# Norm scales behind the projections, paired weight chunks from the second stage on, and the first stage's heads routed 1, 1, 2, 2, 2 at a time

## The chip, the cores and the metric

The kernel runs on one core of a Trainium2 chip. The metric is device time in microseconds (us), the median of several executions. All tensors are float32.

## The reference: what is computed

A decoder trunk of two layers on one sequence of 256 tokens and width 1024. In each layer:

```python
h = rmsnorm(x, g_mix)
proj = h @ w_in          # q/k/v of mixers A and B, low-rank parts of C, 3 gates of 1024 columns
mix = sum_i sigmoid(gate_i) * (y_i @ w_branch_i)      # three attention mixers A, B, C
x = x + mix @ w_out
x = x + peer_ffn(rmsnorm(x, g_ffn))
# peer_ffn: q = h @ w_peer_q; top-16 of 128 sub-keys in two halves, per head (8 heads);
# the 16 best of 16*16 pairs -> 16 expert numbers a head, 128 picks a token;
# out = sum over picks of softmax_gate * gelu(peer_u[pick] . h) * peer_v[pick]
```

and a last rmsnorm with `g_final`. rmsnorm divides a row by the root of its mean square and multiplies column by column with the gains g. So (row / rms * g) @ W equals (row * g) @ W / rms: the row's scale may be applied behind the product, the gains may not.

## The kernel before

The work is cut in four stages: s = 0 and 1 are the two tiles of 128 tokens in layer 1, s = 2 and 3 the same in layer 2. Each stage has a first part (norm, all projections, attention; `dense_first`) and a second part (branches, w_out, norm, the PEER query "pq", routing; `dense_second`). Every engine has its own program in this order and they meet at semaphores.

Weights are streamed from HBM anew in every stage by SyncE (SP), 38.7 MB a stage (estimate from the shapes), in pieces of up to 1 MB: a piece is half the depth (4 blocks of 128 rows) of a chunk of up to 512 columns, so that one run in HBM is 2048 bytes at most (1536 for the A chunks "aq", "ak", "av"). They go round in 4 slots of `weights`; in stage 0, and for the first two pieces of stage 1, also in the buffers `rows`, which are free then. A slot is loaded anew when TensorE (PE) has used it. PE makes a chunk with 8 accumulating matmuls into one of two PSUM banks (`proj`), from `hT`, the transposed normalised row. ScalarE (ACT) copies the banks out (`evac`, L519).

The picks: for every pick GpSimd (POOL) issues an indirect DMA (L499) that gathers 128 rows of 4096 bytes, first all 128 of `peer_u`, then all 128 of `peer_v`, into a ring of 12 buffers `rows`. VectorE (DVE) makes a dot product out of each u row with `acc` (`dot_step`, L706), and an add of each v row (`add_step`, L716); of the v rows 40 a stage (32 in the last) go over PE instead (L1344). These "dots" and "adds" of stage s are spread by hand over the next stage's attention: the tables `FILLS` (dots in the first part), `ADDS` and `IN_ROUTE` (adds in the second). In the last stage nothing is left beside them.

`route(s, first, n, adds)` turns scores of n heads into indices, on DVE; `ROUTES` says how many calls of it there are: in stage 0 four with two heads each, and after the second and the third `EARLY` = 8 dots. In the other stages it is two calls with four heads. POOL may gather the picks of a head as soon as its call is done (`index_ready`), and in stage 0 after 8 gathers also waits for the chunk "c" of stage 1, whose weights lie in the ring.

The norm in the first part (`first_norm`) is: DVE mean square, ACT root, DVE reciprocal and one scaling of the row by rms and gains into `hrow` (L778); then PE transposes and ACT copies into `hT`. That of the PEER part is the same with `h2row` (L974), and ACT copies `h2row` into `acc` (PSUM), which the dots read. The gains come as a broadcast to 128 partitions (`gmix`, `gffn`).

## Time and profile before

| | us |
|---|---|
| median of 3 runs | 1865.53 (1865.22 to 1867.32) |
| the profiled execution, its own time | 1866.02 |
| its span, first to last instruction | 1864.1 |
| mean granted clock of TensorE in it | 0.812 |

The profile page gives for each engine the busy time and its share of the span, the span in 40 slices of 46.6 us with the rate of the DMA engines, and the queues. Stage 0 runs from 0 to about 205 us, stage 1 to 648, stage 2 to 1094, stage 3 to 1528; behind it only picks are left. 704.10 MB are moved.

### The profile page before, as it was taken

The page shows a single profiled execution, that of the slowest core. Times are in us where ns is not written, and L with a number is a line of the kernel's source. Part 1 is how long each engine was busy: PE and PEld are TensorE (multiplying, and loading weights), DVE is VectorE, ACT ScalarE, POOL GpSimd, SP SyncE. Part 2 cuts the span into 40 slices and gives each one's busy share as a digit, 9 for nine tenths or more (in the row PEclk, how much of TensorE's full clock was granted, in tenths as well). Part 3 has the DMA queues.
Part 4 walks back from the last instruction along what each step waited for, and adds up shares of the span by engine and source line. Part 5 has one row for each costly group of instructions (what it writes and reads, how often), then busy time and mean ns, then how long its engine had stood idle before and what let it go on. Part 6 is the DMA issues. An engine that isn't in the chain of part 4 may idle for free.

```text
span 1864.1 us, 11094 instructions
## 1 busy us (share of the span) xinstructions
PE 1122.4 (60%) x2766; PEld 502.3 (27%) x2766; DVE 1456.6 (78%) x2792; ACT 247.7 (13%) x553; POOL 981.1 (53%) x1028
## 2 busy tenths in 40 slices
PE   7988744655577676762667756765558740004655
PEld 4443422332232232331332222333324210001111
DVE  1133998998879983689878997399888999998777
ACT  2231111111011001111102100111202110001010
POOL 0000436555556762456555765155655767777774
PEclk9989977887799978886789987978679985556687
DMA  9946799999999999999999999999999999999997
GB/s 332 330 176 206 281 382 403 404 404 407 401 400 408 376 387 402 337 404 407 404 402 406 387 363 400 366 403 403 407 401 373 409 373 399 410 409 409 410 409 316
DMA packets 235890, 704.10 MB, mean 378 GB/s; under 512 B 19681, under 2 KB 38929, under 8 KB 235827
## 3 DMA queue, kind: packets, MB, share of 16 engines
q0 software_dynamic: 147456, 536.94, 73.3%
q1 hardware_dynamic: 88371, 166.46, 24.7%
q8 instruction: 23, 0.38, 0.1%
q14 instruction: 40, 0.33, 0.0%
HBM read 702.00 MB, written 1.32 MB: 377 GB/s over the span
## 4 chain that ended last, share of the span: by engine, by line
DMA 37%; DVE 35%; PE 16%; POOL 5%; issue 5%; ACT 1%; DVEq 0%; SPq 0%; POOLq 0%
DMA rows<-peer_u,index 15%; PE proj L1157 12%; DVE acc L716 10%; DVE rows L706 10%; DMA rows<-peer_v,index 10%; DMA weights<-w_in 8%; POOL rows L499 5%; DMA weights<-w_out 4%; PE proj L1147 2%; DVE gates L1057 1%; DVE gates L1058 1%; DVE gates L1055 1%; PE proj L1139 1%; DVE bestpos L1026 1%; DVE gates L1029 1%
## 5 line engine op out<-in xcount | busy, mean ns | idle before, releaser
L499 POOL DMA_INDIRECT rows<-peer_u,index x512 | 485.9, 949 | 567.9 <-DVE rows L706 284.4
L706 DVE SCALAR_TENSOR_TENSOR rows<-rows,acc 128x1024 f32<-128x1024 f32 x512 | 606.3, 1217 | 56.5 <-DMA rows<-peer_u,index 50.9
L499 POOL DMA_INDIRECT rows<-peer_v,index x512 | 495.0, 967 | 294.2 <-DVE acc L716 150.9
L1157 PE MATMUL proj<-weights,hT 128*128 128x512 f32 (+2 forms) x960 | 501.4, 680 | 92.1 <-DMA weights<-w_in 73.7
L716 DVE SCALAR_TENSOR_TENSOR acc<-rows,coef,acc 128x1024 f32<-128x1024 f32 x352 | 452.8, 1286 | 95.5 <-DMA rows<-peer_v,index 70.9
L1344 PE MATMUL psT<-rows,attention 128*128 128x512 f32 x304 | 187.7, 702 | 312.8 <-ACT attention L519 172.5
L1157 PEld LDWEIGHTS proj<-weights,hT 128*128 128x128 f32 x960 | 210.9, 228 | 352.5 <-issue 224.8
L1344 PE MATMUL psO<-rows,attention 128*128 128x512 f32 x304 | 173.1, 654 | 0.0
L1344 PEld LDWEIGHTS psT<-rows,attention 128*128 128x128 f32 x304 | 49.9, 202 | 445.2 <-DMA rows<-peer_v,index 264.8
L519 ACT ACTIVATE attention<-ident,coef 128x128 f32<-128x128 f32 x152 | 58.0, 399 | 315.1 <-PE psO L1344 310.7
L1278 PE MATMUL psT<-ident,attention 128*128 128x128 f32 x96 | 23.1, 347 | 125.7 <-DVE recip L923 52.1
L1344 PEld LDWEIGHTS psO<-rows,attention 128*128 128x128 f32 x304 | 63.9, 210 | 83.7 <-issue 83.7
L1147 PE MATMUL proj<-weights,mixers 128*128 128x512 f32 x132 | 68.3, 670 | 15.2 <-DVE attention L949 10.6
L1139 PE MATMUL proj<-ident,mixers 128*128 128x128 f32 x140 | 27.3, 327 | 59.5 <-DVE mixers L873 29.8
L604 ACT ACTIVATE attention<-attention,negmax 128x128 f32<-128x128 f32 (+1 forms) x80 | 34.5, 446 | 198.0 <-DVE negmax L897 198.0
L519 ACT ACTIVATE mixers<-proj 128x512 f32<-128x512 f32 (+3 forms) x44 | 23.3, 538 | 254.5 <-PE proj L1157 244.1
L1278 PEld LDWEIGHTS psT<-ident,attention 128*128 128x128 f32 x96 | 12.8, 168 | 150.8 <-DVE recip L923 56.8
L1157 PE MATMUL proj<-rows,hT 128*128 128x512 f32 (+2 forms) x128 | 52.5, 560 | 1.5 <-ACT hT L519 0.8
L1139 PE MATMUL proj<-ident,hrow 128*128 128x128 f32 x64 | 14.3, 381 | 55.4 <-DVE hrow L778 33.1
L706 DVE DVE_READ_ACCUMULATOR rows<-rows,acc 128x1 f32 x512 | 42.0, 82 | 0.0
L1147 PEld LDWEIGHTS proj<-weights,mixers 128*128 128x128 f32 x132 | 27.2, 215 | 54.7 <-issue 46.6
L832 DVE TENSOR_TENSOR gates<-gates,rope 128x96 f32<-128x96 f32 x16 | 3.1, 252 | 49.3 <-ACT gates L519 49.2
(171 smaller groups left out, 857.7 us busy)
## 6 DMA issues: line engine op xcount, KB each, us to landing
weights<-w_in SPq DMA_DIRECT2D x62, 1024.0 KB, 15.7
weights<-w_out SPq DMA_DIRECT2D x16, 1024.0 KB, 20.1
weights<-w_pq SPq DMA_DIRECT2D x16, 1024.0 KB, 21.2
weights<-w_in SPq DMA_DIRECT2D x20, 768.0 KB, 14.3
rows<-w_in SPq DMA_DIRECT2D x10, 1024.0 KB, 14.9
rows<-peer_u,index POOLq DMA_INDIRECT x512, 13.8
rows<-peer_v,index POOLq DMA_INDIRECT x512, 11.7
weights<-w_c SPq DMA_DIRECT2D x8, 768.0 KB, 13.0
```

What stands on the lines that cost most here:

```text
L499: pool.indirect_dma_start(rows[:, slot, :], None, (peer_u, peer_v)[phase], bass.IndirectOffsetOnAxis(ap=index[:, s % 2, k:k + 1], axis=0))\
L519: return nc.scalar.activation(dst, src, ACT.Copy, scale=scale)
L604: last = nc.scalar.activation(probs[:, b, m, 0:nk], logits[:, b, m, 0:nk], ACT.Exp, bias=negmax[:, b, m:m + 1], **acc)
L706: V.scalar_tensor_tensor(out=rows[:, slot, :], in0=rows[:, slot, :], scalar=1.0, in1=acc[:, :], op0=ALU.mult, op1=ALU.mult, accum_out=acts ...
L716: V.scalar_tensor_tensor(out=after, in0=rows[:, slot, :], scalar=coef[:, k:k + 1], in1=before, op0=ALU.mult, op1=ALU.add).then_inc(rows_us ...
L1026: noted(V.max_index(bestpos[:, h, 0:8], best[:, h, 0:8], c))
L1029: noted(V.match_replace(c, best[:, h, 0:8], c, NEG))
L1139: last = nc.tensor.transpose(bank[0:rows_out, j * P:(j + 1) * P], src, ident[:, :])
L1147: last = nc.tensor.matmul(bank[:, 0:width], lhs[c], rhs[c], start=(c == 0), stop=(c == kc - 1))
L1157: last = nc.tensor.matmul(bank[:, 0:width], hT[:, k, :], w[:, c, :], start=(k == 0), stop=(k == KC - 1))
L1278: last = nc.tensor.transpose(psT[:, at:at + P], probs[:, b, m, c * P:(c + 1) * P], ident[:, :])
L1344: last = nc.tensor.matmul(vsum[half][:, :], diags[:, j % DIAGS, :], rows[:, slot, half * BANK:(half + 1) * BANK], start=(j == 0), stop=(j ...
```

## The change

Three edits.

1. Norms. PE transposes the raw row `xs`; the gains, now a column per block of 128 (`gains`, brought by four small DMAs and one transpose at the start), are multiplied in when the transposed halves are copied into `hT`: by DVE (`turned_x`, two multiplications of 128x512), in stage 1's first part by ACT (eight copies of 128x128). The scale 1/rms is `rms` and is applied by ACT's copies behind the projections. `h2row` is gone: DVE writes the normalised row straight into `acc` (`normalised`), in stage 0 ahead of the routing, in the others behind the routing and the sums of the stage before. The two broadcasts of `g_mix` are gone.
2. Weights. From stage 1 on "aq" and "ak", "bq" and "bk", the gate chunks 2 and 3, 4 and 5, and the two of w_out are loaded side by side: a piece has 2 blocks of depth and two chunks' columns, the same bytes as before. PE fills both banks of `proj` from each of 4 pieces.
3. Routing. Stage 0 routes 1, 1, 2, 2 and 2 heads, with 4, 8 and 8 dots behind the second, third and fourth call. Stage 1's `FILLS` has 6 and 14 dots where 8 and 16 stood, so 56 dots stand ahead of its attention as before.

```diff
-    for half in range(2):
-        half_chunk(s, use, name, half, width)
...
+    def chunk_part(s, name, part):
+        uses, width, parts = USES_OF[name], WIDTH_OF[name], parts_of(name)
+        kc = KC // parts
+        w_arrived(s, name, part)
+        w = w_slot(s, name, part, kc, width * len(uses))
+        for i, use in enumerate(uses):
+            bank = proj[bank_of(s, use)] if part else begin(s, use)
+            for c in range(kc):
+                k = part * kc + c
+                last = nc.tensor.matmul(bank[:, 0:width], hT[:, k, :], w[:, c, i * width:(i + 1) * width],
+                                        start=(k == 0), stop=(k == KC - 1))
...
-ROUTES = (4, 2, 2, 2)
-EARLY = 8
-FILLS = ((0, 0, 0, 0, 0), (0, 8, 16, 16, 2), (20, 12, 14, 10, 2), (20, 12, 14, 10, 2))
+ROUTES = ((1, 1, 2, 2, 2), (4, 4), (4, 4), (4, 4))
+EARLY = {1: 4, 2: 8, 4: 8}
+FILLS = ((0, 0, 0, 0, 0), (0, 6, 14, 16, 2), (20, 12, 14, 10, 2), (20, 12, 14, 10, 2))
...
+            sp.dma_start(gainrow[at:at + KC, :], vec[l].rearrange("(c p) -> c p", p=P)).then_inc(gains_in, 16)
...
 +                act.wait_ge(rms_ready.sem, rms_ready.at(s, 1))
                 for i in range(2):
-                    evac(s, PQR0 + 2 * i, rowtmp[:, i, :])
+                    evac(s, PQR0 + 2 * i, rowtmp[:, i, :], scale=rms[:, 1:2])
...
-                act.wait_ge(h2_ready.sem, h2_ready.at(s))
-                copy(acc[:, :], h2row[:, :]).then_inc(h2_copied.sem, 1)
...
                  mean_square(stat[:, 0:1], xs[:, t, :], hrow[:, :], D).then_inc(mean_ready.sem, 1)
+                if s > 1:
+                    turned_x(s, HT0, 0)
                 dve.wait_ge(root_ready.sem, root_ready.at(s, 0))
-                link(V.reciprocal(stat[:, 8:9], stat[:, 4:5]))
-                V.scalar_tensor_tensor(out=hrow[:, :], in0=xs[:, t, :], scalar=stat[:, 8:9], in1=gmix[:, :],
-                                       op0=ALU.mult, op1=ALU.mult).then_inc(h_ready.sem, 1)
+                V.reciprocal(rms[:, 0:1], stat[:, 4:5]).then_inc(rms_ready.sem, 1)
...
+            def turned_x(s, use, j):
...
+                for i in range(2):
+                    b = bank_of(s, use + i)
+                    dve.wait_ge(proj_ready.sem, proj_ready.at(s, use + i))
+                    V.tensor_tensor(hT[:, 4 * i:4 * i + 4, :], proj[b][:, :].rearrange("p (c t) -> p c t", c=4),
+                                    gains[:, l, j, 4 * i:4 * i + 4].unsqueeze(2).to_broadcast([P, 4, P]), ALU.mult)\
+                        .then_inc(proj_free[b], 1)
...
 -                pe.wait_ge(h2_ready.sem, h2_ready.at(s))
-                for i in range(2):
-                    transposes(s, H2T0 + i, [h2row[:, c * P:(c + 1) * P] for c in range(4 * i, 4 * i + 4)])
+                for i in range(2):
+                    evacuated(s, WO0 + i)
+                    transposes(s, H2T0 + i, [xs[:, s % TILES, c * P:(c + 1) * P] for c in range(4 * i, 4 * i + 4)])
```

VectorE in stage 0, between the sum with w_out's product and the first routing call. Before (`hrow` is the first norm's row, `h2row` the PEER norm's, L778 and L974 their scalings, L999 the first step of a routing call):

```order
L965 TENSOR_TENSOR xs<-proj,xs 128x512 x2
L700 SCALAR_TENSOR_TENSOR hrow,stat<-xs 128x1024
L973 RECIPROCAL stat<-stat 128x1
L974 SCALAR_TENSOR_TENSOR h2row<-xs,stat,gffn 128x1024
L700 SCALAR_TENSOR_TENSOR hrow,stat<-xs 128x1024
L777 RECIPROCAL stat<-stat 128x1
L778 SCALAR_TENSOR_TENSOR hrow<-xs,stat,gmix 128x1024
L999 MAX tops<-sc 128x8 x2
```

and after the change (L1010 is the sum, L822 `turned_x`, L1039 `normalised`, L1052 the first step of a routing call):

```order
L1010 TENSOR_TENSOR xs<-proj,xs 128x512 x2
L822 TENSOR_TENSOR hT<-proj,gains 128x512 x2
L730 SCALAR_TENSOR_TENSOR hrow,stat<-xs 128x1024
L1017 RECIPROCAL rms<-stat 128x1
L1039 SCALAR_TENSOR_TENSOR acc<-xs,rms,gffn 128x1024
L730 SCALAR_TENSOR_TENSOR hrow,stat<-xs 128x1024
L812 RECIPROCAL rms<-stat 128x1
L1052 MAX tops<-sc 128x8 x2
```

What PE waits for, the copy into `hT`, now stands right behind the sum; mean, root and scaling stand behind it.

SyncE's weight loads in stage 2, the part ahead of the attention. Before (blocks of depth x columns, so 4x384 is 1536 bytes in one run):

```order
L421 DMA weights<-w_in 128x4x416 x2
L421 DMA weights<-w_in 128x4x384 x6
L421 DMA weights<-w_in 128x4x512 x6
L388 DMA gffn<-g_ffn 128x1024
L389 DMA keys<-keysT 128x1024
```

and after:

```order
L445 DMA weights<-w_in 128x4x416 x2
L445 DMA weights<-w_in 128x2x768 x4
L445 DMA weights<-w_in 128x4x384 x2
L445 DMA weights<-w_in 128x2x1024 x4
L445 DMA weights<-w_in 128x4x512 x2
L412 DMA gffn<-g_ffn 128x1024
L413 DMA keys<-keysT 128x1024
```

As many pieces with as many bytes, but those of "aq"/"ak" and "bq"/"bk" come in runs of 3072 and 4096 bytes.

## Rows read from the trace of the kernel before

**Rows 1.** Page, part 2: what the DMA engines moved in each of 40 slices.

```profile
GB/s 332 330 176 206 281 382 403 404 404 407 401 400 408 376 387 402 337 404 407 404 402 406 387 363 400 366 403 403 407 401 373 409 373 399 410 409 409 410 409 316
```

**Rows 2.** Stretches: us, busy by engine (xinstructions), PEclk, DMA share, GB/s.

```profile
120.00:140.00 20.00, 15.42 (x44) 8.27 (x44) 3.73 (x12) 7.88 (x11) 0.00 (x0) 0.74 0.00 1
190.00:205.00 15.00, 12.84 (x58) 7.47 (x57) 14.29 (x57) 3.72 (x6) 3.18 (x4) 1.00 0.44 138
690.00:740.00 50.00, 34.07 (x61) 14.26 (x62) 22.32 (x44) 2.74 (x6) 16.52 (x18) 0.80 1.03 402
740.00:760.00 20.00, 14.52 (x35) 6.99 (x35) 0.78 (x3) 4.15 (x8) 0.00 (x0) 0.83 0.94 335
760.00:780.00 20.00, 16.25 (x48) 7.19 (x46) 19.47 (x39) 4.45 (x12) 12.12 (x13) 0.91 0.86 315
1640.00:1690.00 50.00, 0.00 (x0) 0.00 (x0) 47.11 (x77) 0.00 (x0) 37.81 (x41) 0.50 1.03 410
```

**Rows 3.** The chain that ended last, start of the kernel: start, us, what.

```profile
1.65 6.93 DMA gmix<-g_mix
...
12.91 1.73 PE proj L1157 x2
```

**Rows 4.** Timeline of SyncE's queue: the first weight loads.

```profile
2.13 4.99 SPq L421 DMA_DIRECT2D weights<-w_in  x4
```

**Rows 5.** The tile weights, the first load: issue to landing.

```profile
DMA to landing us min/median/max: 8.6/8.6/8.6
```

**Rows 6.** Timeline of PE: w_out's and pq's chunks in stage 0.

```profile
149.87 0.66 PE L1139 MATMUL proj<-ident,hrow 128*128 128x128 f32 x4 [1.08 <-DVE hrow L953]
151.26 13.97 PE L1157 MATMUL proj<-weights,hT 128*128 128x512 f32 x32 [0.73 <-issue]
169.27 1.18 PE L1139 MATMUL proj<-ident,h2row 128*128 128x128 f32 x8 [4.04 <-DVE h2row L974]
171.18 9.98 PE L1157 MATMUL proj<-weights,hT 128*128 128x512 f32 x16 [0.73 <-ACT hT L519]
```

**Rows 7.** Timeline of DVE in stage 0: sum, two heads routed, last index.

```profile
118.46 0.42 DVE L896 TENSOR_TENSOR attention<-acc,bias 128x256 f32<-128x256 f32 x1
...
165.34 0.69 DVE L965 TENSOR_TENSOR xs<-proj,xs 128x512 f32<-128x512 f32 x1 [6.18 <-PE proj L1157]
...
184.40 0.50 DVE L999 MAX8 tops<-sc 128x8 f32<-128x128 f32 x2 [11.62 <-PE sc L1332]
...
187.18 0.48 DVE L999 MAX8 tops<-sc 128x8 f32<-128x128 f32 x2
...
200.43 0.19 DVE L1063 TENSOR_TENSOR index<-gates 128x32 uint32<-128x32 f32 x1
...
267.34 0.19 DVE L1063 TENSOR_TENSOR index<-gates 128x32 uint32<-128x32 f32 x1
```

**Rows 8.** The chain, eight dots of stage 0 (a dot has two rows).

```profile
216.93 9.21 DVE rows L706 x16
```

**Rows 9.** Page, part 3: the queue of the gathers and SyncE's: packets, MB, share of 16 engines.

```profile
q0 software_dynamic: 147456, 536.94, 73.3%
q1 hardware_dynamic: 88371, 166.46, 24.7%
```

**Rows 10.** Timeline of PE in stage 1: mixer C's norm is transposed.

```profile
278.14 0.90 PE L1139 MATMUL proj<-ident,mixers 128*128 128x128 f32 x3 [17.01 <-DVE mixers L820]
```

**Rows 11.** Timeline of DVE, stage 1 to 2: last sum, first dot.

```profile
647.78 0.68 DVE L748 TENSOR_TENSOR xs<-psO,xs 128x512 f32<-128x512 f32 x1
...
651.89 1.22 DVE L706 SCALAR_TENSOR_TENSOR rows<-rows,acc 128x1024 f32<-128x1024 f32 x1
```

**Rows 12.** Timeline of DVE behind stage 3's sums.

```profile
1532.38 0.29 DVE L1070 TENSOR_REDUCE gsum<-pickw 128x8 f32<-128x128 f32 x1 [2.78 <-ACT pickw L633]
```

**Rows 13.** DVE's waits (us, times, longest), 440 to 650 us; below, 565 to 648.

```profile
DVE acc L716 <- DMA rows<-peer_v,index: 15.7, 12, 3.2
...
DVE acc L716 <- DMA rows<-peer_v,index: 1.6, 1, 1.6
```

More of the change, by code:

```diff
@@ L190, in trunk @@
         hT = sb("hT", [P, KC, P])
-        h2row = sb("h2row", [P, D])
+        rms = sb("rms", [P, 2])
         stat = sb("stat", [P, 16])
@@ L406, in load_half @@
-            def load_half(s, name, half):
-                n = s * NW + W_AT[name, half]
-                if (name, half) in W_KEPT and s % TILES:
-                    return
-                old = W_OLD[n]
-                if old is not None:
-                    (was, part), t = W_PIECES[old % NW], old // NW
+                    w, at = {"gate": (w_in, COL_GATE), "gates": (w_in, COL_GATE), "wo": (w_out, 0), "pq": (w_pq, 0)}[kind]
+                    at += i * BANK
+                n = WIDTH_OF[name] * len(USES_OF[name])
@@ L540, in dense_first @@
                     root(s, 0, 1)
-                for i in range(2):
-                    evac(s, HT0 + i, hT[:, 4 * i:4 * i + 4, :])
-                evac(s, PC, crow)
+                if s == 1:
+                    for i in range(2):
+                        b = bank_of(s, HT0 + i)
+                        act.wait_ge(proj_ready.sem, proj_ready.at(s, HT0 + i))
+                        for c in range(4):
+                            last = copy(hT[:, 4 * i + c, :], proj[b][:, c * P:(c + 1) * P], gains[:, 0, 0, 4 * i + c:4 * i + c + 1])
+                        last.then_inc(proj_free[b], 1)
+                norm = rms[:, 0:1]
+                act.wait_ge(rms_ready.sem, rms_ready.at(s, 0))
+                evac(s, PC, crow, scale=norm)
                 if s == 0:
                     tables()
-                evac(s, AQR, rowtmp[:, 0, 0:A_HEADS * HD])
-                evac(s, AKR, rowtmp[:, 1, 0:A_HEADS * HD])
+                evac(s, AQR, rowtmp[:, 0, 0:A_HEADS * HD], scale=norm)
+                evac(s, AKR, rowtmp[:, 1, 0:A_HEADS * HD], scale=norm)
                 evac(s, AQT, qTA[:, :, :], scale=HD ** -0.5)
-                evac(s, AV, vA[:, t, :])
+                evac(s, AV, vA[:, t, :], scale=norm)
                 if s == 0:
@@ L566, in dense_first @@
                 evac(s, CT, cT[:, :, :])
-                evac(s, G0, gates[:, 0:BANK])
+                evac(s, G0, gates[:, 0:BANK], scale=norm)
                 for i in range(2):
@@ L576, in dense_first @@
                         .then_inc(proj_free[b], 1)
-                evac(s, G1, gates[:, BANK:2 * BANK])
+                evac(s, G1, gates[:, BANK:2 * BANK], scale=norm)
                 for i, (h0, h1) in enumerate(((0, 4), (4, 6))):
@@ L586, in dense_first @@
                         exps(s, i, nk)
-                    if i in GATE_HALVES and GATE_HALVES.index(i) % 2 == 1:
-                        g = 2 + GATE_HALVES.index(i) // 2
-                        evac(s, GATES[g], gates[:, g * BANK:(g + 1) * BANK])
+                    if i in GATE_PARTS:
+                        for g in gates_done(s, GATE_PARTS.index(i)):
+                            evac(s, GATES[g], gates[:, g * BANK:(g + 1) * BANK], scale=norm)
                     if 0 <= i - 1 < GROUPS:
@@ L1020, in route @@
                 for h0 in range(first, first + n, 2):
-                    two = [(h, cand[:, h * 256:(h + 1) * 256]) for h in (h0, h0 + 1)]
+                    two = [(h, cand[:, h * 256:(h + 1) * 256]) for h in range(h0, min(h0 + 2, first + n))]
                     for h, c in two:
@@ L1170, in turned, with gate_part @@
                 transposes(s, use, [rowtmp[:, b, j * P:(j + 1) * P] for j in range(blocks)])
-            def gate_half(s, i):
-                g, second = divmod(i, 2)
-                half_chunk(s, GATES[g + 2], ("gate", g + 2), second, BANK)
+            def gate_part(s, i):
+                if s == 0:
+                    g, part = divmod(i, 2)
+                    chunk_part(s, ("gate", 2 + g), part)
+                else:
+                    pair, part = divmod(i, 4)
+                    chunk_part(s, ("gates", 2 + 2 * pair), part)
             def dense_first(s):
```

277 lines of the change are left out of this document (152 added, 125 removed).

## Prediction

> **What bounds the kernel.** First the page's line of GB/s [rows 1]: it says what the transfers did. From the seventh slice on the DMA engines move 400 to 410 GB/s in most slices; 704.10 MB at 410 would be 1717 us. So the kernel is bound by its transfers, except where they are missing. They are missing in three kinds of place. The largest is stage 0: nothing can be gathered before the first heads are routed, and the slices 3 to 5 have 176, 206 and 281. The table of stretches makes it exact [rows 2]: 1 GB/s at 120 to 140 us, when all weight slots are full, and 138 at 190 to 205. The second kind is a hole as each attention begins (335 and 315 at 740 to 780 us), where the ring and the slots are both full. The third is a short stretch as a stage ends. In stage 0 PE sets the pace, for it is busy nearly without a gap from 12.91 us on [rows 3]; then the chain goes over w_out's product, the second norm, pq and the routing on DVE up to the last index at 267 us [rows 6, 7]. What shortens this chain brings all later transfers forward. What is moved in a saturated stretch is worth nothing unless there are fewer bytes or they go faster.
>
> **The change part by part.** The sum is made against the profiled execution, 1866.02 us, of which 1864.1 are its span; it lies 0.5 above the median of 1865.53.
>
> *Start.* The row waited for the broadcast of the gains, issued at 1.65 and landed 6.93 later, then scaling, transposes, copies; the first product came at 12.91 [rows 3]. Now PE needs only x, the identity and four small gain loads. Those are issued 0.48 us apart (1.65 for the broadcast, 2.13 for the next [rows 3, 4]), so the last goes out at 3.1; if it lands after half of the broadcast's 6.93 (it has 4 KB), at about 6.5, transposes and two multiplications of 0.69 [rows 7] would put the first product at 9.5. But the first weights are issued 3 x 0.48 = 1.4 later too, and land 8.6 after their issue [rows 4, 5]: 12.1, less 1.3 for the 0.52 MB of the broadcast that no longer goes ahead of them at some 400 GB/s. That is 10.8. I take **-2.1** (bounds -0.8 and -3.4).
>
> *Second norm in stage 0.* The sum with w_out's second half starts at 165.34, pq's product at 171.18 [rows 6, 7]: 5.84 us. Now: sum 0.69; four transposes, half of 1.18; two multiplications of 0.69, of which the first runs beside the second half's transposes. With hand-overs that ends at 167.6: **-3.6** (to -3.0 if the transposes go at the slow rate). Mean, root, the write into `acc` and stage 1's mean take about 5 us and are hidden by pq's 7; if they were not, the scale `rms` would hold ACT's first copy.
>
> *Clock.* pq's 16 matmuls took 9.98, w_out's 32 took 13.97, so 16 are 6.99 [rows 6]. Ahead of the slow ones PE had idled for 4.04 us; ahead of the fast ones stood transposes too, with idle times of 1.08 and 0.73. The new gap is like the second. So I take the upper clock for pq: **-3.0** (bounds 0 and -3.0). The Trainium skill ("TensorE: Matmul & The Clock Gate", PE-mode transpose) speaks against it: it says that the upper clock does not come on for transposes. By that rule this term would be 0 and the sum 3.0 higher; no row here shows it, for w_out's matmuls ran fast right behind transposes.
>
> *Routing.* A call with two heads takes 184.40 to 200.62, 16.2 us; the part per head is 2.78 [rows 7]. A call with one head halves the wide operations but not the hand-overs: 128x512 is 0.69, 128x256 is 0.42 [rows 7]. Seven of these save about 2, the five steps of the best-of-256 search some 2, the head part 2.8: about 9.4 (bounds: half a call, 8.1, and 16.2 - 2.8 = 13.4). Two such calls cost 18.8 for 16.2: +2.6. Four more dots stand between the calls, 4.6 us by eight in 9.21 [rows 8], but they are work done sooner. So the last index comes at 267.5 - 8.7 + 2.6 + 4.6 = 266.0 with 20 dots done, not 16. In equal work stage 0 is **-6.1**. The transfers agree: the gathers start at about 185 (200.6 - 8.7 - 6.8) and not 201, into a stretch with 138 GB/s. Behind 8 of them POOL waits for stage 1's "c", which comes some 7 us earlier as well (ACT's eight copies take part of the 8.7 back). Behind 265 us the transfers are saturated again and carry the lead on. The norm of mixer C, for which PE idles, comes behind 6 dots, not 8, with the same 56 ahead of attention, so nothing is added.
>
> *Wide runs.* In stages 1 to 3 the paired chunks are 19.9 MB each by their shapes, 59.8 MB. The nearest rows: a stretch with mostly weights moves 402, one with gathers of 4096 bytes alone 410 [rows 2]. 59.8 MB take 148.7 or 145.8 us: **-2.9**. Lower bound 0, if the difference is not the run's length. Upper bound from the queues [rows 9]: 83.4 ns of an engine for a packet of 1884 bytes, 148.3 ns for 3641, so 13.8 ns for any packet; 3 x 5120 packets fewer on 16 engines are 13 us. I stay near the first, since the second mixes in many tiny packets.
>
> *Broadcast of stage 2.* 0.52 MB fewer in a saturated stretch: **-1.3**. That of stage 0 is counted above; that of `g_final` only moves.
>
> *Stage ends.* Into stage 2 and 3 the first dot followed the sum's start by 4.1 us [rows 11]. Now 0.68 + 1.28 (`acc`) + 1.23 (mean) + 2 x 0.69 + 0.2: 4.8, so dots start 0.8 later with the hand-overs, while PE gets `hT` sooner, since it no longer waits for mean, root and scaling, and its weights fill the hole. I take 0 (-1.5 to +1.6 for both). Behind stage 3 DVE waited 2.78 for an exponential that stood behind ACT's copy into `acc` [rows 12]; now the exponential is done before, and DVE writes `acc` in 1.28: **-1.5**.
>
> *Second norm in stages 1 to 3.* pq no longer stands behind the mean, 4 adds and the scaling, some 9 us, but routing there begins behind 10 adds, which wait for rows, and the pieces loaded sooner are the same four. DVE is held about 2.8 us longer behind w_out (two multiplications and the transposes it waits for) and saves 1.4 of scaling. That lies where it waits for v rows (15.7 us in all), and these waits are over by 565 us [rows 13], so they absorb it. Without this cover it would be +1.4 a stage, 4.2 in all. PE's two banks end together, which costs it one ACT copy, 0.6, at each pair, beside waits for weights.
>
> Sum: -6.1 - 2.9 - 1.3 - 1.5 = -11.8, so 1854.2; I say **1854**, with 1849 to 1859 as the likeliest case's own range.
>
> **The rivals.**
> 1. *The wide runs are worth more.* By the packet price above, or because weights in packets of 4 KB get a larger share beside the gathers, so that PE is ready sooner and the hole at 740 to 780 us closes. The hole holds (404 - 335) x 20 + (404 - 315) x 20 over 404 = 7.8 us [rows 2], and stage 3 has one like it. Half of both gives 1846, the packet price 1844. Against it: the last weights ahead of attention land when all bytes have, whoever goes first.
> 2. *The lead of stage 0 is lost.* 16 rows gathered early are 8.4 MB, 21 us of all DMA engines, ahead of stage 1's weights; PE had idled 17.01 us before mixer C's norm [rows 10]. If attention is then held by weights and not by dots, only the other terms stay: 1860.
> 3. *The clock falls over the transposes.* Then pq runs at half rate again, 3.0 us: 1857. The rule of the Trainium skill above ("TensorE: Matmul & The Clock Gate", PE-mode transpose) would have it so.
> 4. *Slower.* Wider weight packets take turns with row packets of the same size in the second parts of stages 1 to 3, so w_out and the gates hold up the v rows. DVE has almost no slack behind 565 us [rows 13] and could not make it good. It decides from 4 us a stage (12 in all); with 5 it would be 1869. Against it: the bytes are the same, and the weights all arrive before 565.
> 5. *Nothing measurable*, because stage 0's gain is eaten by 2.8 and 0.8 us on DVE in each stage and wide runs give none: 1863 to 1867.
>
> **Chances.** Forecast 0.50, rival 1 0.16, rival 2 0.14, rival 3 0.09, rival 4 0.05, rival 5 0.06. A difference under 0.2% (3.7 us) can hardly be told from none. Rivals 1 to 3 are all faster than 1862, so faster 0.88, same 0.07, slower 0.05. The range reaches from the half-closed holes to the lost lead with a little more: 1843 to 1862.
>
> **What would show it.** The first product at about 11 us, the first index near 185, the last index near 266, and pq's 16 matmuls in stage 0 in 7.0. More than 281 GB/s in the fifth slice. A stretch of weights alone at 408 or so instead of 402. The first dot into stage 2 some 5 us behind the sum's start. I am wrong if stage 1's attention does not start 5 to 7 us sooner, or if DVE waits longer for v rows than before.

## The result, and the profile after it

| | before | changed |
|---|---|---|
| median | 1866.42 us (1865.22 to 1869.95, 4 runs) | 1843.45 us (1842.92 to 1843.89, 4 runs) |
| span of the profiled execution | 1864.1 | 1841.5 |

The ratio is 0.9874, with a 95% interval of 0.9857 to 0.9891. The kernel is 23.0 us faster; 12 were forecast. The sign held and so did several terms; the term of the wide runs was far too small.

The page's line of GB/s, of the changed kernel, and its two queues of transfers (packets, MB, share of 16 engines), beside [rows 1] and [rows 9]:

```profile
GB/s 332 315 191 216 363 311 399 409 405 407 405 405 397 376 380 403 407 407 407 407 403 408 383 365 404 404 409 405 408 404 408 399 364 410 409 410 410 409 410 307
...
q0 software_dynamic: 147456, 536.94, 74.1%
q1 hardware_dynamic: 72787, 165.43, 24.4%
```

The gathers are the same packets; SyncE's queue has 15,584 packets fewer for nearly the same bytes. The 337 GB/s of the 17th slice and the 366 of the 26th are gone: 407 and 404.

Where the time went is seen best in a table of moments, read from both timelines (us from the start of the span, one execution of each kernel; "attention" is reached with the 57th dot of the picks of the stage before it).

| moment | before | changed | difference |
|---|---|---|---|
| last index of stage 0 (16 dots done; 20) | 267.5 | 268.7 | +1.2 |
| attention of stage 1 | 325.1 | 320.0 | -5.1 |
| first dot of stage 1's picks | 651.9 | 647.2 | -4.7 |
| attention of stage 2 | 773.8 | 756.6 | -17.2 |
| first dot of stage 2's picks | 1098.3 | 1083.7 | -14.5 |
| attention of stage 3 | 1214.8 | 1190.3 | -24.6 |
| first dot of stage 3's picks | 1533.3 | 1508.9 | -24.3 |
| last add | 1855.3 | 1832.8 | -22.5 |

Stage 0 gave 4.7 us, read at the first dot of stage 1's picks (6.1 forecast). The gain then comes in two jumps, 12.5 us between the first dot of stage 1's picks and stage 2's attention, 10.1 at the same place in the next stage. Some of each is given back behind attention.

At this place the kernel before had a hole. Stretches of before (columns as in [rows 2]):

```profile
745.00:750.00 5.00, 2.13 (x3) 1.10 (x4) 0.05 (x1) 0.00 (x0) 0.00 (x0) 0.70 1.04 387
750.00:755.00 5.00, 5.00 (x8) 1.99 (x8) 0.00 (x0) 0.00 (x0) 0.00 (x0) 0.62 0.86 317
755.00:760.00 5.00, 5.00 (x16) 2.78 (x15) 0.00 (x0) 1.09 (x3) 0.00 (x0) 1.00 0.84 236
760.00:765.00 5.00, 5.00 (x13) 2.12 (x12) 4.50 (x11) 1.43 (x5) 1.60 (x2) 1.00 0.58 202
765.00:770.00 5.00, 4.60 (x18) 2.18 (x17) 5.00 (x11) 1.46 (x3) 2.96 (x4) 1.00 0.81 275
```

The same view of the changed kernel, coarser, since it is even, answers to the rows of 740 to 780 in [rows 2]:

```profile
740.00:760.00 20.00, 14.44 (x49) 6.66 (x48) 16.75 (x33) 4.62 (x12) 10.96 (x12) 1.00 1.03 406
760.00:780.00 20.00, 7.83 (x17) 3.07 (x15) 14.93 (x32) 1.77 (x5) 10.08 (x12) 0.74 1.03 409
```

From 750 to 760 us PE is busy in all of its time, while DVE and POOL do nothing and the transfers fade: the ring has its 12 rows, the slots are full, and everybody waits for PE's chain. (From 742.7 to 747.87 us it is PE that waits for weights.) DVE's timeline of before shows that the wait doesn't begin at attention but behind the 46th of the 56 dots, for ACT, whose copies come in PE's order (`pickw` is the softmax of the picks, L832 the rotation of mixer C's queries, which PE makes late):

```profile
722.18 1.22 DVE L706 SCALAR_TENSOR_TENSOR rows<-rows,acc 128x1024 f32<-128x1024 f32 x1 [0.79 <-DMA rows<-peer_u,index]
...
744.20 0.29 DVE L1070 TENSOR_REDUCE gsum<-pickw 128x8 f32<-128x128 f32 x1 [20.79 <-ACT pickw L633]
...
760.46 0.76 DVE L832 TENSOR_TENSOR gates<-gates,rope 128x96 f32<-128x96 f32 x4 [15.41 <-ACT gates L519]
...
761.60 1.21 DVE L706 SCALAR_TENSOR_TENSOR rows<-rows,acc 128x1024 f32<-128x1024 f32 x1
```

and of the changed kernel:

```profile
726.75 1.22 DVE L736 SCALAR_TENSOR_TENSOR rows<-rows,acc 128x1024 f32<-128x1024 f32 x1 [0.73 <-DMA rows<-peer_u,index]
...
727.90 0.28 DVE L1123 TENSOR_REDUCE gsum<-pickw 128x8 f32<-128x128 f32 x1
...
740.85 0.77 DVE L877 TENSOR_TENSOR gates<-gates,rope 128x96 f32<-128x96 f32 x4 [12.11 <-ACT gates L547]
...
742.00 1.22 DVE L736 SCALAR_TENSOR_TENSOR rows<-rows,acc 128x1024 f32<-128x1024 f32 x1
```

DVE stood still for 37 us (723.4 to 760.5, but for three small operations) and now for 12. Twelve `rows` buffers are 6.3 MB; at the 260 GB/s that the gathers get there (queues, below) the ring takes 24 us to fill (an estimate), so it bridges a wait of 12 us and not one of 37.

PE's chain is ready 20 us sooner (740.85 for 760.46). The two versions without and with wide runs (norms alone; norms and wide, both described below) split this:

```profile
748.86 0.76 DVE L875 TENSOR_TENSOR gates<-gates,rope 128x96 f32<-128x96 f32 x4 [13.75 <-ACT gates L545]
```

```profile
737.01 0.77 DVE L877 TENSOR_TENSOR gates<-gates,rope 128x96 f32<-128x96 f32 x4 [11.19 <-ACT gates L547]
```

So 11.6 us come with the norms edit, of which 9.0 are the earlier start of the stage (first dot at 642.9 for 651.9), and 11.9 with the wide runs; the routing edit takes some back. Why wide runs bring PE's chain forward is shown by the queues between 690 and 720 us (packets, MB, share of 16 engines). Before:

```profile
q0 software_dynamic: 2140, 7.80, 66.0%
q1 hardware_dynamic: 2138, 4.24, 37.4%
```

Changed:

```profile
q0 software_dynamic: 1933, 7.04, 59.5%
q1 hardware_dynamic: 1930, 5.09, 43.5%
```

Both times the two queues moved as many packets, within 3 (some 300 of each 4000 are short ones, under 512 bytes). That is what turns between the queues packet by packet give, and with turns a queue's share of the bytes goes by the length of its packets: with runs of 2048 bytes against rows of 4096 the weights had 141 GB/s (4.24 MB in 30 us), with some runs of 4096 among them 170. The Trainium skill states the same ("DMA: Bandwidth & Descriptors", Queues, rings and completion order: an engine goes round the queues that have work, one whole packet from each).
In stage 0, PE's timeline of the changed kernel, against [rows 3, 6]:

```profile
8.20 3.11 PE L1212 MATMUL proj<-weights,hT 128*128 128x416 f32 x4 [1.05 <-DMA weights<-w_in]
...
70.81 7.13 PE L1212 MATMUL proj<-rows,hT 128*128 128x512 f32 x16 [1.84 <-DMA rows<-w_in]
...
150.96 13.97 PE L1212 MATMUL proj<-weights,hT 128*128 128x512 f32 x32 [0.73 <-issue]
164.77 0.60 PE L1191 MATMUL proj<-ident,xs 128*128 128x128 f32 x4
165.88 0.63 PE L1191 MATMUL proj<-ident,xs 128*128 128x128 f32 x4 [0.51 <-DVE xs L1010]
167.33 7.10 PE L1212 MATMUL proj<-weights,hT 128*128 128x512 f32 x16 [0.83 <-DVE hT L822]
```

The first product starts 4.7 us sooner, w_out's 0.3 in this execution; pq's starts 3.9 sooner and takes 7.10, not 9.98.

### The profile page after: what moved, and what is told of

It is laid out like the page before. It is cut to its first block, busy times and chain, and to the rows that moved or that the text cites. A ratio compares the mean times of both kernels' runs of the same rounds, so it can differ in the third digit from the quotient of the medians.

```text
span 1841.5 us, 11113 instructions
## 1 busy us (share of the span) xinstructions
PE 1112.7 (60%) x2767; PEld 497.7 (27%) x2767; DVE 1463.1 (79%) x2817; ACT 241.8 (13%) x541; POOL 979.1 (53%) x1028
## 4 chain that ended last, share of the span: by engine, by line
DMA 41%; DVE 35%; PE 12%; issue 6%; POOL 5%; ACT 1%; DVEq 0%; SPq 0%; POOLq 0%; ACTq 0%
DMA rows<-peer_u,index 17%; DMA rows<-peer_v,index 15%; DVE acc L746 12%; DMA weights<-w_in 8%; PE proj L1212 8%; DVE rows L736 7%; POOL rows L525 5%; PE proj L1199 1%; DVE gates L1110 1%; DVE gates L1111 1%; DVE gates L1108 1%; DMA rows<-w_in 1%; DVE topi L1055 1%; DVE topi L1062 1%; DVE bestpos L1079 1%
## 5 line engine op out<-in xcount | busy, mean ns | idle before, releaser
L1212 PE MATMUL proj<-weights,hT 128*128 128x512 f32 (+2 forms) x960 | 477.6, 653 | 79.7 <-DMA weights<-w_in 67.0
L1212 PEld LDWEIGHTS proj<-weights,hT 128*128 128x128 f32 x960 | 203.2, 219 | 326.0 <-issue 212.6
L1199 PE MATMUL proj<-weights,mixers 128*128 128x512 f32 x132 | 73.0, 709 | 13.5 <-DVE attention L994 10.6
L1342 PEld LDWEIGHTS psT<-ident,attention 128*128 128x128 f32 x96 | 13.5, 176 | 161.8 <-DVE recip L968 57.5
L547 ACT ACTIVATE mixers<-proj,rms 128x512 f32<-128x512 f32 (+2 forms) x28 | 18.1, 646 | 194.2 <-PE proj L1212 194.2
L1191 PEld LDWEIGHTS proj<-ident,mixers 128*128 128x128 f32 x140 | 19.4, 165 | 86.5 <-DVE mixers L918 30.7
## 6 DMA issues: line engine op xcount, KB each, us to landing
weights<-w_pq SPq DMA_DIRECT2D x16, 1024.0 KB, 15.8
```

Source lines behind the costliest of these rows:

```text
L547: return nc.scalar.activation(dst, src, ACT.Copy, scale=scale)
L1191: last = nc.tensor.transpose(bank[0:rows_out, j * P:(j + 1) * P], src, ident[:, :])
L1199: last = nc.tensor.matmul(bank[:, 0:width], lhs[c], rhs[c], start=(c == 0), stop=(c == kc - 1))
L1212: last = nc.tensor.matmul(bank[:, 0:width], hT[:, k, :], w[:, c, i * width:(i + 1) * width], start=(k == 0), stop=(k == KC - 1))
L1342: last = nc.tensor.transpose(psT[:, at:at + P], probs[:, b, m, c * P:(c + 1) * P], ident[:, :])
```

## The experiments

All ratios are against runs of the kernel before on the same chip (medians 1866.83, 1867.03 and 1867.42 us in the three groups, four kernels each). In the tables of moments, a difference is to the profiled execution of the kernel before.

### The three edits apart

The norms edit (with the broadcasts) alone; both other edits undone:

```diff
-ROUTES = ((1, 1, 2, 2, 2), (4, 4), (4, 4), (4, 4))
-EARLY = {1: 4, 2: 8, 4: 8}
-FILLS = ((0, 0, 0, 0, 0), (0, 6, 14, 16, 2), ...
+ROUTES = ((2, 2, 2, 2), (4, 4), (4, 4), (4, 4))
+EARLY = {2: 8, 4: 8}
+FILLS = ((0, 0, 0, 0, 0), (0, 8, 16, 16, 2), ...
-DOUBLE = ([("c", (PC,), C_WIDTH), ("aqk", (AQR, AKR), 384), ...
+DOUBLE = ([("c", (PC,), C_WIDTH), ("aq", (AQR,), 384), ("ak", (AKR,), 384), ...
```

> The changed kernel with single chunks in all stages and the old routing of stage 0: the norms' edit alone. Three theories of where the 23 us come from. A (shares): packets of the weights' queue and of the gathers' queue take turns, so packets of 4 KB give the weights a larger share; PE reaches attention in stages 2 and 3 while rows still flow, and the hole there closes. B (packet price): every packet costs some ns, saved evenly wherever wide runs are loaded, 7.5 us by the trace. C (norms): the hole closes because hT comes sooner, whatever the packets. A and B expect 6 to 9 us under the kernel before (pq in stage 0 sooner and at the upper clock, and the end), the hole at some 750 us as deep as before. C expects 15 us or more.

The norms and the routing edit, narrow runs (the lower half of that diff alone):

> The changed kernel with single chunks in all stages: norms and routing, no wide runs. A expects 6 to 10 us under the kernel before and the holes ahead of attention in stages 2 and 3 back in full (about 8 us each). B expects 15 us (23 less 7.5). C expects 20 us or more.

The norms and the wide runs, old routing (the upper half alone):

> The changed kernel with the old routing of stage 0 (2, 2, 2, 2 heads, 8 and 8 dots, FILLS of before). The forecast gave routing as +2.6 on the chain for work done sooner, net gain about 2 with 2 dots fewer ahead of mixer C's norm. All theories expect nearly the changed kernel's time, 0 to 3 us more than it, so 20 to 23 us under the kernel before.

The changed kernel, with each wide piece brought by two DMAs of half its columns. So the order of the work is that of the changed kernel and the packets are those of before:

```diff
-                sp.dma_start(w_slot(s, name, part, src.shape[1], src.shape[2]), src).then_inc(w_in_sem[W_SLOT[n]], 16)
+                dst = w_slot(s, name, part, src.shape[1], src.shape[2])
+                pieces = 1 if name in BRANCHES else len(USES_OF[name])
+                cols = src.shape[2] // pieces
+                for i in range(pieces):
+                    at = slice(i * cols, (i + 1) * cols)
+                    sp.dma_start(dst[:, :, at], src[:, :, at]).then_inc(w_in_sem[W_SLOT[n]], 16)
```

> The changed kernel with each wide piece loaded by two DMAs of half the columns: the same pieces, the same order on PE, but runs of 1536 and 2048 bytes. A expects the time of the version with single chunks, 13 to 16 us more than the changed kernel, with the holes back. B expects 7.5 us more, without a hole. If the order on PE (two banks filled together) were what helps, it stays at the changed kernel's time.

| kernel | us (range) | ratio | attention of stage 1, 2, 3 | last add |
|---|---|---|---|---|
| norms | 1854.25 (1851.29 to 1856.7) | 0.9932 [0.9919, 0.9945] | -8.4, -11.6, -11.5 | -11.3 |
| norms, routing | 1859.24 (1858.27 to 1859.66) | 0.9961 [0.9948, 0.9973] | -6.0, -9.1, -5.9 | -6.6 |
| norms, wide | 1839.59 (1838.38 to 1843.11) | 0.986 [0.9846, 0.9875] | -8.5, -19.5, -29.1 | -26.3 |
| all three | 1843.45 (1842.92 to 1843.89) | 0.9874 [0.9857, 0.9891] | -5.1, -17.2, -24.6 | -22.5 |
| all three, wide pieces split | 1859.15 (1856.5 to 1863.45) | 0.9964 [0.9951, 0.9976] | | |

Three things follow. The norms edit is worth 12.6 us (1866.83 - 1854.25). The wide runs are worth 14.7 (1854.25 - 1839.59) or 15.8 (1859.24 - 1843.45), and all of it is the packets' length, for with the wide pieces split the time is that of narrow ones (1859.15 to 1859.24). The split kernel brings these chunks with twice as many DMAs as the narrow one, in runs of the same length, so the number of DMAs costs nothing either. The routing edit *costs* 5.0 us with narrow runs and 3.9 with wide ones; without it the kernel is faster than the changed one. Each interval is some 2.5 us to either side, so a difference of two versions is known to 3 or 4 us.

Of the theories, A (shares) had the second and the fourth (7.6 us under the kernel before, for 6 to 10; 15.7 us for the split, for 13 to 16). For the norms alone no theory had the 12.6 us: A and B expected 6 to 9, C 15 or more. For the norms with wide runs all expected 0 to 3 us more than the changed kernel, and it was 3.9 less.

The moments also say where wide runs pay. Against the norms kernel, the one with norms and wide runs is 0.2 us later at the first dot of stage 1's picks (643.06 for 642.85), 6.1 sooner at that of stage 2's (1079.66 for 1085.79) and 15 sooner at the end: nothing in stage 1, where DVE is the bound up to attention and no hole stands, and all in stages 2 and 3.

The price of the routing is on DVE. Last index of stage 0, norms alone (first row) and the changed kernel (second):

```profile
258.65 0.19 DVE L1114 TENSOR_TENSOR index<-gates 128x32 uint32<-128x32 f32 x1
```

```profile
268.52 0.19 DVE L1116 TENSOR_TENSOR index<-gates 128x32 uint32<-128x32 f32 x1
```

With routing and norms alone the same row ends at 266.6, against 258.8: 7.8 later, of which 4.6 are the four more dots. So two calls for one head cost 3.2 us more than one for two heads. The first index came 6.3 us earlier (185.4 for 191.7) and the transfers with it, but DVE sets the pace up to stage 1's attention, with the same 56 dots ahead of it: attention comes 2.4 us later (-6.0 for -8.4), the first dot of stage 1's picks 3.0.

### Which wide pieces count

Only "aq"/"ak" and "bq"/"bk" in pairs, the pieces ahead of attention:

```diff
-           (("gates", 2), (G2, G3), BANK), (("gates", 4), (G4, G5), BANK)]
+          + [(("gate", g), (GATES[g],), BANK) for g in range(2, 6)]
-          + [("wo2", (WO0, WO0 + 1), BANK)] + ...
+          + [(("wo", i), (WO0 + i,), BANK) for i in range(2)] + ...
```

> The changed kernel, but in stages 1 to 3 only aq/ak and bq/bk are loaded in pairs (runs of 3072 and 4096 bytes, ahead of attention); the gate pairs and w_out go back to runs of 2048. Narrow throughout was 15.7 us slower than the changed kernel. Theory A (long weight packets take a larger share beside the gathers, so TensorE gets its weights sooner and the hole ahead of attention closes): nearly all of it is kept, 1844 to 1848, and the first dot behind attention's start in stage 1 (dot 56) and stage 2 comes as in the changed kernel, within 3 us. Theory B (each long packet saves the same time, wherever it stands): in proportion of the pieces, 16 of 40 a stage, so some 6 of the 15.7 us are kept: 1853.

Only the gates and w_out in pairs:

```diff
-DOUBLE = ([("c", (PC,), C_WIDTH), ("aqk", (AQR, AKR), 384), ("av", (AV,), 384), ("bqk", (BQR, BKR), BANK),
+DOUBLE = ([("c", (PC,), C_WIDTH), ("aq", (AQR,), 384), ("ak", (AKR,), 384), ("av", (AV,), 384),
+           ("bq", (BQR,), BANK), ("bk", (BKR,), BANK),
```

> The changed kernel, but in stages 1 to 3 only the gate pairs and w_out are loaded in pairs; aq, ak, bq, bk go back to runs of 1536 and 2048 bytes. Theory A (share beside the gathers ahead of attention): the hole at 745 to 780 us is back, little is kept, 1855 to 1859. Theory B (each long packet saves the same): 24 of 40 pieces, some 9 of the 15.7 us are kept: 1850.

Ahead alone: 1847.97 us (1845.18 to 1848.54), ratio 0.9893 [0.9879, 0.9907]. Behind alone: 1854.44 (1850.8 to 1856.53), 0.9927 [0.9915, 0.994]. Of the 15.8 us the pieces ahead keep 11.3 (1859.24 - 1847.97) and those behind 4.8, together 16.1, so the two add up within the noise. Theory A's ranges were nearly right (1847.97 for 1844 to 1848, 1854.44 for 1855 to 1859), theory B's not (1853 and 1850). The pieces ahead are 2048 of the 5120 packets saved a stage and are worth more than twice what those behind are worth, and yet the ones behind are worth more than a little. Stretches of the first kernel:

```profile
740.00:760.00 20.00, 14.58 (x43) 6.75 (x44) 16.05 (x31) 3.66 (x9) 11.09 (x12) 0.91 1.04 401
760.00:780.00 20.00, 10.25 (x29) 4.53 (x28) 17.47 (x39) 2.78 (x7) 12.37 (x14) 0.79 1.03 401
```

and of the second:

```profile
740.00:760.00 20.00, 20.00 (x48) 9.09 (x46) 8.06 (x19) 2.77 (x8) 3.42 (x4) 0.87 0.86 309
```

Wide pieces ahead close the hole; wide ones behind leave it. Behind 760 us both this first kernel and the changed one are saturated, with 401 GB/s where the gates come in runs of 2048 bytes and 409 where they come in 4096: this is the time of the packets themselves. The mean of the trace's records of single weight packets gives it: 86.5 ns for 2048 bytes (between 690 and 710 us, before) and 163.4 ns for 4096 (between 690 and 720 us, changed), so two short ones take some 9.5 ns more than a long one. For 3072 packets fewer in each of three stages that makes 3 x 3072 x 9.5 / 16 = 5.5 us of all engines (an estimate); 4.8 was measured, though stage 1 gains nothing, so the agreement is not a proof.

### The hole without the packets

If the hole is a wait of DVE with a full ring, it can be filled in the narrow kernel too, by dots. The first try put four more ahead of attention:

```diff
-FILLS = (..., (20, 12, 14, 10, 2), (20, 12, 14, 10, 2))
+FILLS = (..., (20, 12, 14, 14, 2), (20, 12, 14, 14, 2))
```

> Norms edit alone (old routing, narrow weight runs; measured 1854.3), and in stages 2 and 3 four more dots stand ahead of attention, 60 and not 56. The bytes and packets are the same. Theory A (transfers stand still because the ring is full while TensorE still waits for weights): the four more gathers (2.1 MB, some 5 us) fill a part of the hole in each of two stages, so 4 to 9 us faster: 1845 to 1850, and 745 to 780 us shows more GB/s. Theory B (only packets' own time matters, the hole is paid back elsewhere): 1854, no change.

> Norms and wide runs with the old routing (measured 1839.6), and 60 dots ahead of attention in stages 2 and 3. Theory A: there is no hole left to fill, so no gain, 1839 to 1842 (a little slower if attention starts later and its vector work crowds the end). Theory B: 1839.6. If both this and the narrow one gain by the same amount, the hole ahead of attention is not what the wide runs closed.

Narrow: 1855.41 us (1851.59 to 1858.93), 0.9937 [0.9923, 0.9951], no gain, where 4 to 9 us were expected. Wide: 1841.95 (1840.68 to 1842.31), 0.9862 [0.9848, 0.9877], 2 us above the one without, in the expected range and within the noise. The miss was one of place: the fourth number of `FILLS` is spent behind the rotation, and the rotation is what DVE waits for. The second try moves ten dots ahead of it, with the same 56 in all:

```diff
-FILLS = (..., (20, 12, 14, 10, 2), (20, 12, 14, 10, 2))
+FILLS = (..., (20, 12, 24, 0, 2), (20, 12, 24, 0, 2))
```

> Norms edit alone, narrow weight runs, old routing (measured 1854.3). In stages 2 and 3 ten dots are moved from behind the rotation of mixer C's queries to ahead of it: 20, 12, 24, 0, with 56 ahead of attention as before. The trace of the run with 60 dots shows why that one gained nothing: VectorE stands still from 717 to 751 us behind the 46th dot, for it waits for mixer C's queries from TensorE, and the four more dots stood behind this wait. Theory A (the hole is this wait: ring full, slots full, while TensorE is behind with its weights): the ten dots run in the wait, the slices from 745 to 765 us fill, 3 to 8 us faster than 1854.3. Theory B (only the packets' own time counts): no change, 1854. Theory D (weights come later as the gathers go on taking two thirds of the engines, so the hole only moves): also no change, but the stretch without transfers stands some 10 to 20 us later.

> Norms and wide runs, old routing (measured 1839.6), with the same ten dots moved ahead of the rotation in stages 2 and 3. VectorE waits only from 725 to 738 us there and the ring bridges it, so there is no hole to fill. Theory A: no gain, 1839 to 1843. Theory B: 1839.6.

Narrow: 1848.37 us (1846.64 to 1850.17), 0.9903 [0.9887, 0.9918], 5.9 us faster than without. Wide: 1839.93 (1839.0 to 1841.67), 0.9856 [0.984, 0.9871], no gain. The norms kernel, a stretch in the hole of stage 2, then the whole neighbourhood of the holes of stages 2 and 3:

```profile
745.00:755.00 10.00, 10.00 (x28) 4.81 (x28) 6.11 (x15) 2.61 (x7) 2.82 (x3) 1.00 0.76 256
735.00:780.00 45.00, 35.74 (x86) 16.22 (x86) 30.86 (x65) 7.48 (x19) 20.68 (x23) 0.78 0.96 354
1160.00:1230.00 70.00, 49.82 (x130) 22.86 (x129) 39.67 (x81) 12.65 (x26) 26.67 (x28) 0.85 0.99 373
```

and of the same with ten dots moved:

```profile
745.00:755.00 10.00, 9.81 (x27) 4.50 (x25) 1.19 (x6) 2.61 (x7) 0.00 (x0) 1.00 1.04 402
770.00:775.00 5.00, 2.93 (x7) 0.95 (x5) 5.00 (x9) 0.00 (x0) 3.74 (x4) 1.00 0.59 186
735.00:780.00 45.00, 29.45 (x76) 13.05 (x76) 16.37 (x39) 6.41 (x16) 10.17 (x11) 0.86 0.97 366
1160.00:1230.00 70.00, 49.68 (x129) 22.54 (x130) 38.84 (x79) 12.77 (x26) 24.67 (x26) 0.84 1.02 392
```

In stage 2 the hole is filled at its place, but most of it comes back at 765 to 775 us, where DVE now waits 16 us for PE's first scores: while the ring goes on, the weights keep their small share and arrive later. So in stage 2 theory D holds, as far as one execution of each shows: the first dot of stage 2's picks comes at 1085.76 us, for 1085.79 without the move. In stage 3 more of the hole is gone (392 GB/s for 373), and there the time is gained: 1513.87 for 1519.90 at the first dot of stage 3's picks. Theory A has the sign and the size of the whole, theory D has stage 2.

How much of what wide runs bring is the hole, and how much the packets' own time? The holes can be counted from these rows. Against 403 GB/s, the norms kernel lacks (403 - 354) x 45 / 403 = 5.5 us of transfers in stage 2 and (403 - 373) x 70 / 403 = 5.2 in stage 3, together some 10.7; with ten dots moved 4.1 and 1.9, that is 4.7 less, and 5.9 was gained. With norms and wide runs both stretches have 408 GB/s and no hole. This leaves about 4 of the 14.7 us for the packets' own time. Two other readings make that part larger: with the holes partly closed by dots, wide runs are still worth 8.4 us (1848.37 - 1839.93), of which up to 6 are what is left of the holes; and the 3072 packets a stage behind attention were worth 4.8 us with the holes open, so all 5120 would be 8.0. All of these are estimates from differences with 3 or 4 us of noise. So of the 14.7 to 15.8 us the holes are 7 to 11 and the packets' own time 4 to 8; no run parts them more finely.

Five dots moved in the wide kernel, as a try for a better version:

> Norms and wide runs, old routing (measured 1839.6), with five dots moved ahead of the rotation in stages 2 and 3 (20, 12, 19, 5). All theories: 1838 to 1841; it is run as a try for a better version, since the rotation then comes at the moment at which the queries are there.

1841.83 us (1840.65 to 1843.9), 0.9871 [0.9856, 0.9886]: nothing gained, a little above the expected range and within the noise of the one with none moved.

### Packets made shorter

If length sets the share, shorter runs must lose it. The norms kernel, with "aq", "ak", "bq" and "bk" of stages 1 to 3 brought in halves of their columns:

```diff
+def pieces_of(s, name):
+    return 2 if s > 0 and name in ("aq", "ak", "bq", "bk") else 1
...
+                pieces = pieces_of(s, name)
+                cols = src.shape[2] // pieces
+                for i in range(pieces):
+                    at = slice(i * cols, (i + 1) * cols)
+                    sp.dma_start(dst[:, :, at], src[:, :, at]).then_inc(w_in_sem[W_SLOT[n]], 16)
```

> Norms edit alone with old routing (measured 1854.3), but aq, ak, bq and bk of stages 1 to 3 are loaded by two DMAs of half the columns each: runs of 768 and 1024 bytes where 1536 and 2048 stood, the same bytes. Theory A (an engine takes turns between the two queues packet by packet, so that a short weight packet gets a smaller share): beside the gathers weights fall from some 140 to 75 to 95 GB/s and rows rise to 290 or more, TensorE gets its last weights ahead of attention later, and the hole grows: 10 to 20 us slower, 1864 to 1874. Theory B (each packet costs some 8 ns more on its engine, 12288 packets more over 16 engines): 6.5 us slower, 1861, with an unchanged share in bytes.

1866.22 us (1864.51 to 1871.74), ratio 1.0 [0.999, 1.0009]: 12.0 us slower than the norms kernel, nearly all that the norms had gained, and in theory A's range. Its queues between 690 and 720 us:

```profile
q0 software_dynamic: 2495, 9.08, 77.1%
q1 hardware_dynamic: 2752, 2.73, 26.8%
```

The weights have 91 GB/s and not 141, the rows 303 and not 260. The turns aren't strict here (1.10 weight packets to one row packet), but the share in bytes follows the length, which theory B excluded. The hole is longer too; DVE's waits between 640 and 780 us (us, times, longest):

```profile
DVE gsum L1130 <- ACT pickw L675: 31.4, 1, 31.4
...
DVE gates L884 <- ACT gates L554: 7.3, 1, 7.3
```

39 us in one piece, for 33 in the norms kernel (715.5 to 748.9), with 3.6 us of waits for rows left: the rows come fast, the dots are done early, and all wait for the weights. The same two stretches as above:

```profile
735.00:780.00 45.00, 36.98 (x106) 17.61 (x104) 26.72 (x57) 11.06 (x24) 16.91 (x18) 0.88 0.93 341
1160.00:1230.00 70.00, 53.07 (x132) 24.06 (x132) 28.35 (x59) 12.45 (x25) 19.07 (x21) 0.84 0.91 325
```

Against 403 GB/s as before they lack 6.9 and 13.5 us, some 10 more than in the norms kernel: most of the 12.0 are the holes, above all stage 3's. A packet of 1024 bytes takes 48.0 ns on the mean, so halving costs 9.5 ns again; by that price 12,288 packets more would be 7.3 us, more than the holes leave, so this price times the number of packets overstates the cost here (both are estimates).

## Why the forecast was off, step by step

**Wide runs: the failed step.** The term was -2.9 and the runs show -14.7 to -15.8. It failed in both halves: the packets' own time, and the hole ahead of attention, which the sum had at nothing.

The packets' own time was read from two stretches of before, 402 and 410 GB/s, over the 59.8 MB of the paired chunks alone. The forecast called the stretch with 402 one "with mostly weights"; by its queues it is not, for between 690 and 720 us 7.80 of some 12.05 MB are rows in packets of 4096 bytes, so its rate says too little of short runs. Single packets' records give some 9.5 ns for each packet fewer, 9.1 us for 15,360 of them if all counted (an estimate), and the runs leave 4 to 8, not 2.9. The other reading in the forecast, 13.8 ns a packet and 13 us, mixed in packets of other kinds and was too high. That rival 1's 1844 by this price is the measured time is luck: it has no hole in it.

The hole was named in rival 1, at 7.8 us for one and the same for stage 3, with half of both, 7.8, as the rival's gain; 7 to 11 were measured, and with wide runs both holes are gone, not half of them. It was set aside with a sentence that is wrong: "the last weights ahead of attention land when all bytes have, whoever goes first". Which bytes go first is what decides. Rows are gathered ahead until the ring is full, and DVE empties it only up to its own wait behind the 46th dot. When the rows have the larger share, the ring is full early, and then the engines stand idle while PE works through its weights. DVE's timeline of before, with 37 us of standing still at that place, would have told it; the forecast read the GB/s of the stretch and not who waited for what in it. The two branches of rival 1 were also taken as one or the other, and both came.

**Start.** -2.1 was forecast, the first product came 4.7 us sooner, since the first weights landed 4.9 us after their issue and not 8.6 [rows 5], without the broadcast ahead of them. Not all of it lasts: PE now waits 1.84 us for the weights of gate 1, where before it found them landed, 1.4 us ahead (70.92 us, product at 72.30). So the weights were a close second behind PE's row without a gap [rows 3]. What is left at w_out's product differs between executions: 0.3 in the changed kernel's profile, but 2.7 in the norms kernel's (148.52 for 151.26) and 2.4 with the routing (148.87), and stage 0 is the same program in these three up to there. The forecast -2.1 lies within that, so this term cannot be called wrong.

**Second norm in stage 0 and the clock.** Both held. pq's product begins 3.9 us sooner, 0.3 of it from the start, so -3.6 as forecast, and takes 7.10 for 9.98, -2.9. Stretches of the changed kernel (w_out's product; transposes; pq):

```profile
151.00:164.70 13.70, 13.70 (x32) 6.06 (x33) 0.69 (x1) 1.16 (x1) 0.00 (x0) 1.00 0.71 241
164.70:167.30 2.60, 1.29 (x9) 0.78 (x7) 2.14 (x4) 0.00 (x0) 0.00 (x0) 1.00 0.88 280
167.30:174.40 7.10, 7.07 (x16) 2.96 (x16) 3.83 (x7) 0.59 (x2) 0.00 (x0) 1.00 1.05 402
```

The granted clock is 1.00, 2.4 GHz, in all three. Before, pq's product had 0.71 on the mean of its time, behind 4.04 us without work [rows 6]. Rival 3 falls. The Trainium skill ("TensorE: Matmul & The Clock Gate", PE-mode transpose) says that the upper clock does not come on for transposes. The trace shows that here the eight transposes between two products did not take it away: 1.00 in all three rows.

**Routing.** The size held: the first call takes 9.7 us for a forecast of 9.4, and the pair costs 3.2 for 2.6. Its first and last row on DVE, to [rows 7]:

```profile
177.83 0.50 DVE L1052 MAX8 tops<-sc 128x8 f32<-128x128 f32 x2 [5.87 <-PE sc L1397]
...
187.32 0.17 DVE L1116 TENSOR_TENSOR index<-gates 128x16 uint32<-128x16 f32 x1
```

Stage 1's attention comes 2.4 us later by it, as the term says; at the end the edit costs 3.9 to 5.0, and why the loss grows was not found. What the edit is for did not come: the transfers start 6 us earlier and gain nothing by it, because DVE is the bound until stage 1's attention. Stage 0 as a whole gave 4.7 for 6.1. Rivals 2 and 5 fall: stage 1's attention starts 5.1 us sooner, in the 5 to 7 that the forecast named.

**Broadcast, stage ends, second norm in the others.** The norms kernel gives 12.6 us in all. What was forecast for the same parts is 2.1 + 3.6 + 3.0 + 1.3 + 1.5 = 11.5; the runs measured the sum of these parts, not each of them. At stage 3's end DVE goes from `acc` straight on, without the 2.78 us of [rows 12]; in the changed kernel:

```profile
1506.85 1.29 DVE L1039 SCALAR_TENSOR_TENSOR acc<-xs,rms,gffn 128x1024 f32<-128x1024 f32 x1
1508.05 0.28 DVE L1123 TENSOR_REDUCE gsum<-pickw 128x8 f32<-128x128 f32 x1
```

Into stage 2 the first dot follows the last sum by 4.57 us (642.60 to 647.17) for 4.11 [rows 11], where 4.9 was forecast.

The waits for v rows between 440 and 650 us are 19.0 us, 15.7 before [rows 13]. That was named as a sign of being wrong, and it isn't one: in the changed kernel no such wait is left behind 565 us, so they lie further ahead, and the second parts together lose nothing by them. Rival 4 falls: from the last dot of one stage's picks to the first of the next the difference goes from -4.7 to -4.7, from -13.3 to -14.5 and from -21.0 to -24.3, so no second part became longer.

With the terms as measured, in either order: -12.6 for the norms, +5.0 for the routing and -15.8 for the wide runs, or -12.6, -14.7 and +3.9: -23.4, the whole difference between the two kernels' runs there. Against the forecast's terms the wide runs are 12 to 13 us more, the norms 1 more, and the routing takes 1 to 2 back.

**Open.** The holes of stages 2 and 3 were not closed one at a time, and the split between hole and packets' own time is known only as a range. Nor was it found why some 4 us of each jump are given back behind attention (from -17.2 to -13.3 by the last dot of stage 1's picks). With the gates in short runs 4.4 are given back in stage 2, so it is not the length of the gates' packets.

## What to carry to other kernels

Where two queues share the DMA engines and both have work, lengthen the packets of the one that others wait for: here its share of the bytes went by its packets' length against the other's. Where transfers fade for a moment, look for the engine that stopped consuming, and at what instruction; work moved ahead of that wait can fill it, work behind it cannot, and the hole may come back at the next wait, as in stage 2 here. In a stretch where one engine is the bound, cutting its work in smaller calls to feed another cost the whole overhead.

The best version is the change without its third edit, 1839.59 us, 3.9 below the changed kernel; with narrow runs the same edit costs 5.0.

## What was not expected of the hardware

- Two queues with packets of 4096 and 2048 bytes moved 2140 and 2138 packets in 30 us; with 4096 and 1024 bytes 2495 and 2752, so the turns are not strictly even. Rates in bytes were 260 to 141 and 303 to 91 GB/s.
- A weight packet takes 48.0 ns for 1024 bytes, 86.5 for 2048, 163.4 for 4096 on the mean in saturated stretches; each halving costs some 9.5 ns. 401 and 409 GB/s are what a mix with short and one with long runs reach.
- Stage 0 is the same program in the norms kernel and in the changed one up to w_out's product, which starts at 148.5 us in the profile of the one and at 151.0 in that of the other; a difference of 2 us between moments of two single executions means little.
- The first weights landed 4.9 us after their issue with four loads of 4 KB ahead of them, and 8.6 with a broadcast of 0.52 MB ahead.
